# Second expert's first three weight pieces sent to three empty places, and second-layer weight rows read in 8 KB runs, in a one-core decoder step

## The diff under test

Pieces 0 to 2 of expert 1 (the second) no longer wait for expert 0 to free their slots: they go into three other 8 KB-wide places, two in the scratch tile `arena` and one in `hT`, the normed stream, which nobody reads any more once it has been turned into rows. Each is sent after expert 0's piece of the same number has landed and its place is empty. The slots 0 to 2 so skipped take expert 2's pieces as soon as expert 0's have been read; from piece 3 of expert 2 on the conditions are the old ones. SyncE has experts 0 to 2 written out.

The rows of w2 are given to partitions in another order: within each half of 512 rows partition p holds the four neighbouring rows 4p to 4p+3, so that a piece brings two neighbouring rows, 8 KB in one run, to each partition. TensorE's four transposes of the activation read every fourth column to match (`act_[:, j:512:4]`).

The second register load of `extra` (where an expert's extra rounds begin) moves inside the branch that needs it.

```diff
+AHEAD = 3
+        ahead = [at(14848, 2 * D), at(12544, 2 * D), hT[:, :, :].rearrange("p k n -> p (k n)")[:, 0:2 * D]]
+        def is_ahead(e, i):
+            return isinstance(e, int) and e == 1 and i < AHEAD
+        def w_piece(e, i):
+            return ahead[i] if is_ahead(e, i) else ring[:, w_slot(i), :]
         def load_rounds(eng, e):
-            return (eng.value_load(rounds[0:1, 0, bass.ds(e, 1)], ...),
-                    eng.value_load(rounds[0:1, 1, bass.ds(e, 1)], ...))
+            return eng.value_load(rounds[0:1, 0, bass.ds(e, 1)], ...)
+        def rounds_so_far(eng, e):
+            return eng.value_load(rounds[0:1, 1, bass.ds(e, 1)], ...)
...
                 for q in range(4):
-                    last = mm(half_of(1 + q // 2, q % 2), x[:, k, :], ring[:, w_slot(k), 512 * q:512 * (q + 1)],
+                    last = mm(half_of(1 + q // 2, q % 2), x[:, k, :], w_piece(e, k)[:, 512 * q:512 * (q + 1)],
...
                 for j in range(4):
-                    last = tp(bank[3][:, P * j:P * (j + 1)], act_[:, P * j:P * (j + 1)], ident[:, :])
+                    last = tp(bank[3][:, P * j:P * (j + 1)], act_[:, j:512:4], ident[:, :])
...
-                n, r0 = load_rounds(pe, e)
+                n = load_rounds(pe, e)
                 with pe.If(n > 0):
+                    r0 = rounds_so_far(pe, e)
...
-            w2 = d["moe_w2"][0].rearrange("e (k p) n -> p e k n", p=P)
-            def expert_in(e, ready):
-                for i in range(EPI):
+            w2 = d["moe_w2"][0].rearrange("e (h p k) n -> p e h k n", p=P, k=4)
+            def expert_in(e, ready, first=0):
+                for i in range(first, EPI):
                     ready(i)
                     dst = ring[:, w_slot(i), :]
                     if i < KC:
                         sp.dma_start(dst, w1[:, e, i, :]).then_inc(w_here[w_slot(i)], 16)
                     else:
-                        f = 2 * (i - KC)
+                        h, k = (i - KC) // 2, 2 * ((i - KC) % 2)
                         sp.dma_start(dst.rearrange("p (k n) -> p k n", k=2),
-                                     w2[:, e, f:f + 2, :]).then_inc(w_here[w_slot(i)], 16)
+                                     w2[:, e, h, k:k + 2, :]).then_inc(w_here[w_slot(i)], 16)
...
             expert_in(0, first_ready)
-            with sp.Fori(1, E) as e:
+            for i in range(AHEAD):
+                if i == 0:
+                    sp.wait_ge(b1_made, 1)
+                elif i == 1:
+                    sp.wait_ge(*piece_read(NP["xa_o", 3]))
+                else:
+                    sp.wait_ge(tok_turned, 2 * TT)
+                sp.wait_ge(w_here[w_slot(i)], w_count(i))
+                sp.dma_start(ahead[i], w1[:, 1, i, :]).then_inc(w_here[w_slot(i)], 16)
+            expert_in(1, lambda i: sp.wait_ge(w_free, i + 1), AHEAD)
+            def third_ready(i):
+                if i < AHEAD:
+                    sp.wait_ge(w_free, i + 1)
+                    sp.wait_ge(w_here[w_slot(i)], 16 + w_count(i))
+                else:
+                    sp.wait_ge(w_free, EPI + (i + 1))
+            expert_in(2, third_ready)
+            with sp.Fori(3, E) as e:
                 expert_in(e, lambda i: sp.wait_ge(w_free, e * EPI - EPI + (i + 1)))
```

More of the change, by code:

```diff
@@ L478, in load_rounds @@
         def load_rounds(eng, e):
-            return (eng.value_load(rounds[0:1, 0, bass.ds(e, 1)], min_val=0, max_val=(T - 1) // CAP),
-                    eng.value_load(rounds[0:1, 1, bass.ds(e, 1)], min_val=0, max_val=E * (T - 1) // CAP))
+            return eng.value_load(rounds[0:1, 0, bass.ds(e, 1)], min_val=0, max_val=(T - 1) // CAP)
+        def rounds_so_far(eng, e):
+            return eng.value_load(rounds[0:1, 1, bass.ds(e, 1)], min_val=0, max_val=E * (T - 1) // CAP)
         def bank_rows(eng, n, rows):
@@ L1944, in extra @@
             def extra(e, first):
-                n, r0 = load_rounds(dve, e)
+                n = load_rounds(dve, e)
                 with dve.If(n > 0):
+                    r0 = rounds_so_far(dve, e)
                     c0 = [0]
@@ L2428, in extra @@
             def extra(e, first):
-                n, r0 = load_rounds(act, e)
+                n = load_rounds(act, e)
                 with act.If(n > 0):
+                    r0 = rounds_so_far(act, e)
                     with act.Fori(0, n) as j:
```

## What the kernel has to compute

```python
def moe(h, router_w, router_b, moe_w1, moe_b1, moe_w2, moe_b2):      # 32 experts, 4 chosen per token
    xt = h.reshape(-1, d)                                            # (288, 1024)
    logits = (xt @ router_w + router_b).astype(jnp.float32)
    top_v, top_i = lax.top_k(logits, TOP_K)
    gate = jax.nn.softmax(top_v, axis=-1)
    combine = jnp.sum(jax.nn.one_hot(top_i, N_EXPERTS, dtype=jnp.float32) * gate[..., None], axis=1)
    out = jnp.zeros((xt.shape[0], d), jnp.float32)
    for e in range(N_EXPERTS):
        hid = xt @ moe_w1[e] + moe_b1[e]                             # w1[e]: 1024 x 2048
        act = clamped_swiglu(hid[:, :D_FF], hid[:, D_FF:])
        out = out + combine[:, e:e + 1] * (act @ moe_w2[e] + moe_b2[e]).astype(jnp.float32)   # w2[e]: 1024 x 1024
    return out.astype(h.dtype).reshape(bsz, t_len, d)
```

## The kernel as it stood

| | |
|---|---|
| median of 3 runs | 1824.3 us (1820.53 to 1837.26) |
| profiled execution, its own time | 1824.34 us |
| span in the profile | 1822.6 us |
| PE busy, share of the span | 1668.0 us, 92% |
| DVE, ACT busy | 717.2 us, 363.1 us |
| DMA moved | 501.81 MB, mean 275 GB/s |
| weight pieces of the experts (ring<-in_moe_w) | 384 of 1024.0 KB, median 19.8 us from issue to landing |
| granted TensorE clock, mean | 0.965 |

### Its profile

One profiled execution on the slowest core, in us unless ns is written; L12 is line 12 of the kernel. 1 busy time (PEld: TensorE's weight loads), 2 busy tenths in 40 slices (PEclk: granted clock), 3 DMA queues, 4 the chain that ended last, 5 costly groups with the idle time before them and its releaser, 6 DMA issues.

```text
span 1822.6 us, 26911 instructions
## 1 busy us (share of the span) xinstructions
PE 1668.0 (92%) x9786; PEld 954.6 (52%) x9787; DVE 717.2 (39%) x1763; ACT 363.1 (20%) x990; POOL 122.4 (7%) x160
## 2 busy tenths in 40 slices
PE   7998998899989999897889999999998999899987
PEld 6666776788878577665333333333333333333333
DVE  4664787677543322523323223232322222222223
ACT  2333534545222100311101010010101010101012
POOL 2000211122111000040000000000000000000000
PEclk8998999899999899998999999999999999999999
DMA  8872663553233543592999999999999999999995
GB/s 200 157 130 48 89 102 79 85 104 106 88 110 118 168 145 121 195 332 108 394 401 419 416 419 416 419 416 418 417 418 417 418 417 418 418 417 418 417 417 212
DMA packets 146249, 501.81 MB, mean 275 GB/s; under 512 B 10673, under 2 KB 72530, under 8 KB 113248
## 3 DMA queue, kind: packets, MB, share of 16 engines
q1 hardware_dynamic: 139298, 484.24, 73.6%
q0 software_dynamic: 2704, 9.70, 1.8%
q10 hardware_dynamic: 4177, 6.92, 1.2%
HBM read 492.25 MB, written 9.43 MB: 275 GB/s over the span
## 4 chain that ended last, share of the span: by engine, by line
PE 65%; DMA 11%; DVE 9%; SPq 8%; ACT 3%; issue 3%; ACTq 0%; DVEq 0%
PE bank L1126 14%; PE bank L570 12%; DMA ring<-in_moe_w 11%; PE bank L1142 9%; PE bank L641 9%; SPq L1296 4%; SPq L1299 4%; PE bank L662 3%; PE bank L806 1%; PE bank L901 1%; PE bank L863 1%; PE bank L899 1%; PE bank L1167 1%; DVE arena L1942 1%; DVE arena L1940 1%
## 5 line engine op out<-in xcount | busy, mean ns | idle before, releaser
L1126 PE MATMUL bank<-ring,arena 128*64 128x512 f32 x2048 | 470.6, 599 | 14.4 <-DMA ring<-in_moe_w 9.6
L1126 PEld LDWEIGHTS bank<-ring,arena 128*64 128x64 f32 x2048 | 139.0, 137 | 286.4 <-issue 221.9
L1142 PE MATMUL bank<-ring,arena 128*64 128x512 f32 x1024 | 249.4, 644 | 24.3 <-ACT arena L2454 24.3
L1987 DVE TENSOR_TENSOR xT<-xT,bank 128x288 f32<-128x288 f32 x256 | 99.5, 448 | 293.9 <-PE bank L1168 293.9
L641 PE MATMUL bank<-hT,ring 128*128 128x288 f32 x640 | 173.2, 414 | 1.4 <-ACT arena L2199 1.4
L1142 PEld LDWEIGHTS bank<-ring,arena 128*64 128x64 f32 x1024 | 78.2, 147 | 175.1 <-issue 172.2
L1983 DVE SCALAR_TENSOR_TENSOR arena<-bank,arena 128x512 bf16<-128x512 f32 x32 | 24.0, 751 | 294.2 <-ACT arena L2440 294.2
L2446 ACT ACTIVATE arena<-arena 128x512 f32<-128x512 f32 x32 | 20.2, 630 | 567.6 <-DVE arena L1938 567.6
L641 PEld LDWEIGHTS bank<-hT,ring 128*128 128x128 f32 x640 | 117.8, 194 | 28.4 <-issue 2.1
L570 PE MATMUL bank<-hT,ring 128*128 128x288 f32 x496 | 127.6, 414 | 0.0
L1573 DVE SCALAR_TENSOR_TENSOR SC<-arena,prm,SC 128x256 f32<-128x256 f32 x240 | 112.5, 532 | 1.1
(11 more groups left out here) (370 smaller groups left out, 1848.0 us busy)
## 6 DMA issues: line engine op xcount, KB each, us to landing
ring<-in_moe_w SPq DMA_DIRECT2D x384, 1024.0 KB, 19.8
ring<-in_w_in SPq DMA_DIRECT2D x32, 1024.0 KB, 11.3
ring<-in_xa_kv SPq DMA_DIRECT2D x8, 1024.0 KB, 5.7
ring<-in_cache_mem_k SPq DMA_DIRECT2D x8, 1024.0 KB, 4.9
ring<-in_cache_mem_v SPq DMA_DIRECT2D x8, 1024.0 KB, 4.9
ring<-in_state_gdn POOLq DMA_DIRECT2D x8, 512.0 KB, 6.1
out_state_s<-ring POOLq DMA_DIRECT2D x8, 512.0 KB, 4.5
ring<-in_conf_pw SPq DMA_DIRECT2D x4, 1024.0 KB, 5.1
```

What stands on the lines that cost most here:

```text
L1126: last = mm(half_of(1 + q // 2, q % 2), x[:, k, :], ring[:, w_slot(k), 512 * q:512 * (q + 1)], start=False, stop=(k == KC - 1), skip_group ...
L1142: last = mm(half_of(b, n), act_T[:, f % 4, CAP * (f // 4):CAP * (f // 4 + 1)], ring[:, w_slot(KC + i), o:o + 512], start=(f == 0), stop=(f ...
L1987: tt(xT[:, c, :], xT[:, c, :], bank[SCATTER[c % 4]][:, 0:T], ALU.add).then_inc(scat_add, 1)
```

## Forecast, written ahead of the run

The prediction took the transfers to bound the experts' stage: 1824.3 - 9.6 (8 KB runs) - 0.5 (pieces sent ahead) gives about 1814 us, between 1802 and 1826.

## Measured

New time over old: 0.9941, so faster.

| | before | after |
|---|---|---|
| median of 11 runs each | 1823.52 us | 1812.58 us |
| lowest to highest | 1819.28 to 1837.26 us | 1810.61 to 1818.87 us |
| ratio, 95% interval | | 0.9941 [0.9923, 0.9959] |
| the profiled execution: own time, span | 1824.34, 1822.6 us | 1817.3, 1815.6 us |

The kernel is 0.6% faster, 10.9 us by the medians. The profiled execution of after is one of the longer of its kernel, so its span differs by 7.0 us only.

What follows compares the result with a forecast made beforehand.

Steps and rivals of the forecast that it cites:

- The step from the rate to the time: Experts' stage: 8 KB runs lift w2 transfers from 407 to 421 GB/s, 0.34 us an expert, 9.6 us over 28 experts.
- The stretch behind the last activation: After expert 31's activation: 31.3 us to the kernel's end, with no gain counted there.
- The mean of 29 experts: Expert 2 to expert 31: 29.55 us an expert, read as transfer-bound, against 28.38 where TensorE does not wait.
- The step on the pieces sent ahead: Idle stretch around 845 us: 7.5 us of transfers move there, but the lead ends at 944 to 947; 0.5 counted.
- TensorE's start: Before the experts: the early transfers may slow it a little; no size given.
- The moved register load: Second load of `extra`, moved into its branch: not on the path, so no gain counted.
- The way to a slower kernel: Strongest rival: transposes take 2.7 instead of 0.67 us, TensorE 30.4 an expert, end about 1847; over 1% slower, chance 0.05.
- The room: Experts' stage: TensorE's own pace leaves 29 x 1.17 = 34 us, so it does not take back the transfers' gain.

## Afterwards

### Why the prediction was right, and which terms it mis-sized

**The main cause.** The kernel became 0.6% faster (ratio 0.9941 [0.9923, 0.9959], 1823.52 to 1812.58 us) because the second-layer weights come in runs of 8 KB instead of 4 KB. From 950 to 1780 us the transfers run without a gap, at 422 instead of 418 GB/s, and the landing of the last pieces sets the end of the stage of the experts. In the chain of work that ended last, a transfer stands ahead of the last products of expert 31's first layer, before and then after (start us, us, what):

```profile
1762.57 26.67 DMA ring<-in_moe_w
```

```profile
1755.09 28.24 DMA ring<-in_moe_w
```

With the runs alone changed, the ratio was 0.9959 [0.9946, 0.9972]; with the whole change except that the runs were 4 KB again, in the same new order of rows, it was 1.0022 [0.9999, 1.0045].

**The step from the rate to the time.** The prediction read two levels in the steady stage, 421 GB/s and about 407, took the lower for the 4 KB runs, and priced their rise to the upper one at 0.34 us an expert, 9.6 us in all. The mechanism was right: before, the slow stretches came back in every expert; after, no 3 us stretch between 1320 and 1440 us is under 415 GB/s, and the mean rate of 950 to 1780 us rose from 418 to 422. Per engine of 16 the two levels mean 8192 B at 26.3 GB/s = 311 ns for one 8 KB run, and 322 ns for two of 4 KB (407 GB/s), so about 10 ns for one more run, an estimate. The Trainium skill says in Perfetto Trace Analysis, DMA Optimizations, of small transfers that batching them into larger ones, for instance from 2 KB to 4 or 8 KB, can improve the throughput dramatically. Here the transfer stayed at 1 MB and only the run within it doubled, from 4 to 8 KB; this trace agrees in direction, and the size is 3% of the rate of the bytes concerned (407 to 421 GB/s).

**The size of that term was somewhat high, and a second gain made it good by luck.** An expert's 12 pieces are 12.58 MB, which take 30.1 us at 418 GB/s and 29.8 at 422: 0.3 us an expert instead of 0.34, and 8.4 us over 28 experts instead of 9.6. In a second profiled execution of the whole change, on another chip, the activation of expert 31 comes at 1782.81 us, 8.5 before the 1791.27 of the kernel before; in the first one it comes at 1785.36. That one had moved less by 950 us, 304 GB/s against 313 over 120 us, 1.1 MB or 2.6 us at 422 GB/s.

The stretch behind the last activation, put at nothing by the prediction, went from 31.3 to 30.2 us. That is TensorE's clock. Chain of waits and busy time by stretch of the last expert, before and then after (the clock is the third number from the end):

```profile
1794.20 1.13 PE bank L1133 x4
...
1796.00 9.56 PE bank L1142 x32
...
1797.00:1800.00 3.00, 3.00 (x10) 0.85 (x8) 0.00 (x0) 0.00 (x0) 0.00 (x0) 0.50 0.20 79
1800.00:1803.00 3.00, 3.00 (x14) 0.94 (x12) 0.00 (x0) 0.00 (x0) 0.00 (x0) 0.84 0.00 0
```

```profile
1788.28 0.76 PE bank L1147 x4
...
1789.72 8.81 PE bank L1156 x32
...
1791.00:1794.00 3.00, 3.00 (x10) 0.79 (x8) 0.00 (x0) 0.00 (x0) 0.00 (x0) 0.64 0.11 44
1794.00:1797.00 3.00, 3.00 (x16) 1.00 (x14) 0.00 (x0) 0.00 (x0) 0.00 (x0) 1.00 0.00 0
```

The four transposes and the 32 products of the second layer took 10.69 us before and 9.57 after, 1.1 less, as the granted clock was lower for longer before. All seven profiled executions show it: the stretch behind the last activation is about 31.3 us with 4 KB runs and 29.8 to 30.2 with 8 KB. What makes the drop longer with 4 KB runs was not traced. So 8.5 + 1.1 = 9.6 us stand between the spans of the kernel before and of the second execution, 1822.6 and 1813.0 us. The last 1.3 us to the 10.9 of the medians stay open.

**The mean of 29 experts does not measure the transfers.** The prediction read the 29.55 us from expert 2 to expert 31 as the pace of the transfers; that mean fell by 0.24 us only, to 29.31. It holds two parts. The activations (first and last start, us), before and then after, in the first and in the second part:

```profile
L1938 DVE TENSOR_SCALAR arena<-bank x14: 691/691/692, 934.4 to 1310.1; 128x512 f32<-128x512 f32 x14
...
L1938 DVE TENSOR_SCALAR arena<-bank x15: 691/691/693, 1338.5 to 1760.2; 128x512 f32<-128x512 f32 x15
```

```profile
L1972 DVE TENSOR_SCALAR arena<-bank x23: 691/692/692, 935.4 to 1576.4; 128x512 f32<-128x512 f32 x23
...
L1972 DVE TENSOR_SCALAR arena<-bank x6: 691/692/692, 1606.3 to 1755.0; 128x512 f32<-128x512 f32 x6
```

In the first part TensorE goes at its own pace on pieces that had landed in the ring earlier: up to 1310 us before it waits for no weights at all, and up to 1577 us after for 0.6 us in all. An expert takes 28.90 us there before and 29.14 after. Only in the second part does it go at about the pace of the transfers, 30.12 us and 29.74. The transfers are slower than TensorE all along, and this reaches the activations when the ring holds nothing more in store.

**The step on the pieces sent ahead held.** The prediction gave them 0.5 us of the 7.5 us that their transfer takes, because the lead would end where the transfers next wait for TensorE to free slots. Sent ahead alone they gave a ratio of 1.0012 [0.9998, 1.0025]. The trace shows the lead being given back: 301 GB/s instead of 365 from 860 to 890 us, then 37.3 MB moved between 830 and 950 us in both kernels. On top of the faster runs a gain from them is not shown (0.9943 with, 0.9949 without, on one chip; their medians lie 2.6 us apart). A piece sent early shortens the kernel only if the transfers stay the limit from there to the end. Here pieces 8 to 11 of expert 1 still need the slots that expert 0's second layer frees (the kernel before sends them from 879.5 us on), and the queue had run low there before the change as well, 132 GB/s at 878 to 881 us. Nor did the early transfers delay TensorE's start, as had been feared: the gap in TensorE's instruction stream ahead of expert 0 was 4.40 us before (847.35 to 851.75) and 4.30 with the pieces sent ahead alone (847.25 to 851.55). The moved register load, which the prediction put off the path, was not timed by itself; without it and the pieces sent ahead the ratio was 0.9959 [0.9946, 0.9972], with it, on another chip, 0.9949 [0.9935, 0.9962], intervals that overlap.

**The way to a slower kernel did not come about.** It needed transposes of every fourth column that take 2.7 us an expert. They take 0.76 instead of 0.67 us. The two answers on that line, before and after (engine, operation, tiles; duration ns min/median/max):

```profile
L1133 PEld LDWEIGHTS bank<-ident,arena x112: 137/140/143, 965.4 to 1763.4; 128*128 128x128 f32 x112
L1133 PE MATMUL bank<-ident,arena x112: 272/273/329, 965.4 to 1763.5; 128*128 128x128 f32 x112
```

```profile
L1147 PEld LDWEIGHTS bank<-ident,arena x116: 195/209/220, 968.2 to 1788.6; 128*128 128x128 f32 x116
L1147 PE MATMUL bank<-ident,arena x116: 283/283/386, 968.2 to 1788.7; 128*128 128x128 f32 x116
```

The strided activation is the operand that is loaded: its load goes from 140 to 209 ns and the product from 273 to 283. That is 0.09 us an expert, which TensorE's room takes up.

**The room was there, but is smaller than was said.** The prediction set TensorE's own pace at 28.38 us an expert, by one interval, and the room at 34 us over 29 experts. Over the 13 experts that did not wait for weights the pace was 28.90, so the room was 29 x 0.65 = 19 us; after, with 29.14 against 29.31, it is 5. The single interval was one of those without a drop of TensorE's clock, and such a drop costs 1.7 us: of two experts of after that follow one another, the one with a drop took 29.90 us (1314.02 to 1343.92) and the one without 28.21. Before and after, 960 to 1790 us, TensorE's waits for weights (engine, line, what it waited for: us, times, longest):

```profile
PEld bank L1126 <- DMA ring<-in_moe_w: 59.2, 60, 2.3
```

```profile
PEld bank L1140 <- DMA ring<-in_moe_w: 20.9, 26, 1.4
```

The weight loads run beside products, so these sums are not time won; but what is left is about a third. Another gain in the transfers would soon meet TensorE's own pace.

### What to carry to other kernels

Look for the two levels of transfer rate in stretches of some microseconds, not only at the mean: a mean of 418 GB/s that looked like a ceiling was 421 and 407 in turn, and the lower one belonged to the shorter runs. An order of rows that both factors of a product share can be chosen for the transfer; here it cost 0.09 us an expert in the transposes and gave 0.3 in the transfers. A mean interval between experts is not the pace of the transfers as long as the consumer lives on what a ring holds: look where the waits for weights begin. Before sending work ahead into an idle stretch, find the next moment at which the transfers wait for the consumer: a lead that does not outlast that moment is worth nothing at the end, however idle the stretch was.

### What the hardware showed unexpectedly

TensorE's clock halves for some microseconds in some experts. Chain of waits of after, start us, us, what: two experts that follow one another.

```profile
1494.50 7.09 PE bank L1156 x32
...
1522.71 8.78 PE bank L1156 x32
```

The same 32 products of the second layer take 7.09 us in one and 8.78 in the next, and the two experts take 28.2 and 29.9 us from activation to activation. A like drop stands in the stretches of after at 1377 to 1380 us, where the granted clock is 0.50, that is 1.2 GHz; between 1374 and 1377 us TensorE had been busy for 1.18 of 3 us, waiting for the activation. The mean granted clock is 0.965 before and 0.963 after, so over the whole kernel this explains none of the difference; in the last expert it does, 1.1 us.

A load of 128 x 128 float32 numbers into TensorE that reads every fourth column takes 209 ns instead of 140, while the product behind it is 10 ns longer only.
